# Router logits taken from the residual stream, with the norm applied per token afterwards

## The chip, the cores and the metric

The kernel runs on one core of a Trainium2 chip. The metric is device time in microseconds (us) of one execution. All arithmetic is fp32.

## The reference

Two consecutive layers of a hybrid trunk process 256 tokens (128 context tokens, called the prompt, and 128 latent tokens, called the sample) of width 1024. Layer 0 mixes with a bidirectional state-space scan beside windowed attention, layer 1 with gated linear attention. After each mixer comes a mixture of experts, and its router is what the change rewrites. Cut to that part:

```python
h = rms_norm(x, norm_ffn_w) * (1 + scale) + shift     # scale, shift: one vector per request group
g_logit = t @ w_rg + b_rg                             # t: the 256 rows of h; 4 expert groups
g_sel = argmax(g_logit)                               # first of the maxima
g_prob = softmax(g_logit)[g_sel]
e_logit = (t @ w_re + b_re)[:, g_sel, :]              # the 4 experts of that group
top_v, top_i = top_k(softmax(e_logit), 2)
combine = one_hot(g_sel) * (top_v / sum(top_v)) * g_prob     # (token, 16)
act = silu(t @ w_gate[e]) * (t @ w_up[e]) * combine[:, e]
out = sum over e of act @ w_down[e];  x = x + gate * out
```

The adaLN vectors (shift, scale, gate) are silu(c) @ w_ada + b_ada.

## The kernel before

The residual stream is xT, features on partitions: 8 tiles (KT = 8) of 128 features by 256 tokens; tokens 0 to 127 are the prompt (s = 0), 128 to 255 the sample (s = 1). The adaLN vectors lie in mods, whose columns 24 to 31 hold the FFN shift and 32 to 39 the FFN scale already folded with the norm weight. Each engine has its own instruction stream written by hand, and the streams meet only at counting semaphores; `step` on VectorE makes each small instruction wait for the one before it. An fp32 matmul shows as two instructions in the trace, a transpose (`turn`, line 461) as one. All other matmuls come from line 302.

**The router stage**, once per layer, runs as follows. VectorE adds the mixer's output to xT (`add_out`, line 1624, in layer 0; `residual`, line 1448, in layer 1). ScalarE squares each tile into hT (line 1112), TensorE averages the squares over features for all 256 tokens (`sums` in layer 0, `norm` in layer 1), ScalarE takes the square root (line 1115) and VectorE the reciprocal (line 1429). VectorE then scales hT tile by tile (line 1439) and ScalarE adds the shift (line 1122). TensorE multiplies the finished hT by the 20 router columns in four column groups of 32 (`narrow`), VectorE copies the four partial sums (`fold_copy`, line 1404) and TensorE adds them with the fold matrix. VectorE selects: a chain of small instructions from line 1755 to line 1787 gives the group, the two experts, their weights CMB and the selection SEL. TensorE counts each token's rank in its expert, VectorE writes the dispatch matrix DISP and the weighted one DISW (lines 1804 and 1806, 1024 columns each, two of each), TensorE transposes hT to token order, and ScalarE copies that into xtok (line 1315).

**The expert loop** takes the 16 experts in 8 pairs of 64 token slots each. `gather(0)` multiplies xtok by DISP; the result is copied in halves by ScalarE (line 1320) and VectorE (line 1814). Before pair 0, TensorE also transposes DISW in 16 pieces and ScalarE copies them to CT (line 1342). A pair then runs gate, up, the gather of the next pair, transposes of the activations (copied by ScalarE, line 1337), the scatter of the pair before, and down. The scatters of all pairs add into PSUM banks 4 to 7, which eight matmuls of 256 columns with a zero operand clear ahead of the loop.

Weights come by 1 MB transfers on the queue that SyncE issues, into six ring slots and six borrowed buffers; a slot is refilled when the matmul that last read it has signalled. In layer 0 the last eight pieces of w_ada (`ada(32)` to `ada(39)`) are multiplied inside the router stage: four before the router matmuls, four after. `ada_turn(5)` transposes their sum, `ada_mods(5)` on VectorE adds the bias.

## Time and profile before

| | us |
|---|---|
| median of three runs | 1083.6 (1081.25 to 1084.53) |
| the profiled execution's own time | 1084.59 |
| its span, first to last instruction | 1082.5 |
| mean granted TensorE clock, as a share of full | 0.948 |

The span is read from the trace of the profiled execution alone; 2.09 us of that execution lie outside it. In the rows below, PE is TensorE's matmuls, PEld its weight loads, DVE VectorE, ACT ScalarE, POOL GpSimd and SP SyncE. A timeline row gives start, duration, engine, line, operation, output and inputs by name, shapes, the count of instructions merged, and in brackets the idle time before with what ended it.

### The profile page before, as it was taken

The page shows a single profiled execution, that of the slowest core. Times are in us where ns is not written, and L with a number is a line of the kernel's source. Part 1 is how long each engine was busy: PE and PEld are TensorE (multiplying, and loading weights), DVE is VectorE, ACT ScalarE, POOL GpSimd, SP SyncE. Part 2 cuts the span into 40 slices and gives each one's busy share as a digit, 9 for nine tenths or more (in the row PEclk, how much of TensorE's full clock was granted, in tenths as well). Part 3 has the DMA queues.
Part 4 walks back from the last instruction along what each step waited for, and adds up shares of the span by engine and source line. Part 5 has one row for each costly group of instructions (what it writes and reads, how often), then busy time and mean ns, then how long its engine had stood idle before and what let it go on. Part 6 is the DMA issues. An engine that isn't in the chain of part 4 may idle for free.

```text
span 1082.5 us, 12931 instructions
## 1 busy us (share of the span) xinstructions
PE 1000.4 (92%) x5294; PEld 631.5 (58%) x5294; DVE 282.6 (26%) x578; ACT 201.8 (19%) x406; POOL 35.4 (3%) x35
## 2 busy tenths in 40 slices
PE   5899999999998999999996999779877999999994
PEld 2677757767775444444443888559746444444433
DVE  2456542343326000000004100470544000000003
ACT  2224231322214100000003101400132000000002
POOL 0602120000000000000000000000000000000000
PEclk9899999999999999999999999775898999999997
DMA  9986456585787799999996444010055999999960
GB/s 368 336 313 224 157 203 234 198 322 208 289 320 296 321 424 424 424 424 424 425 418 207 132 148 148 0 40 0 1 233 238 420 424 424 425 423 425 423 289 39
DMA packets 81665, 302.84 MB, mean 280 GB/s; under 512 B 5261, under 2 KB 49047, under 8 KB 50903
## 3 DMA queue, kind: packets, MB, share of 16 engines
q1 hardware_dynamic: 73808, 295.91, 69.3%
q10 hardware_dynamic: 7047, 5.49, 1.6%
q0 software_dynamic: 768, 0.83, 0.3%
q8 instruction: 32, 0.52, 0.2%
q14 instruction: 10, 0.08, 0.0%
HBM read 298.81 MB, written 3.41 MB: 279 GB/s over the span
## 4 chain that ended last, share of the span: by engine, by line
PE 88%; DVE 6%; ACT 2%; DMA 2%; issue 1%; SPq 1%; DVEq 0%; ACTq 0%
PE ps L302 86%; PE ps L461 2%; DMA conv<-in_w_ada_dram 2%; DVE rstd L1429 1%; DVE wide L1806 0%; DVE wide L1804 0%; SPq L320 0%; ACT L1115 0%; DVE conv L1702 0%; DVE hT L1439 0%; DVE hT L1435 0%; ACT hT L1122 0%; DVE wide L1677 0%; DVE wide L1676 0%; DVE wide L1695 0%
## 5 line engine op out<-in xcount | busy, mean ns | idle before, releaser
L302 PE MATMUL ps<-ring,wide 128*64 128x512 f32 x768 | 171.0, 594 | 1.5 <-ACT wide L1337 1.5
L302 PE MATMUL ps<-hT,ring 128*128 128x256 f32 x576 | 127.7, 381 | 0.0
L302 PEld LDWEIGHTS ps<-hT,ring 128*128 128x128 f32 x576 | 108.5, 190 | 19.7 <-issue 5.4
L302 PEld LDWEIGHTS ps<-ring,wide 128*64 128x64 f32 x768 | 53.7, 137 | 107.1 <-issue 105.1
L302 PE MATMUL ps<-conv,wide 128*64 128x512 f32 x384 | 112.6, 593 | 0.0
L302 PE MATMUL ps<-wide 128*128 (+4 forms) x512 | 85.7, 336 | 2.1 <-DVE wide L1818 1.6
L302 PEld LDWEIGHTS ps<-wide 128*128 128x128 f32 (+1 forms) x512 | 73.1, 188 | 11.4 <-DVE wide L1818 3.4
L302 PEld LDWEIGHTS ps<-conv,wide 128*64 128x64 f32 x384 | 35.7, 137 | 72.3 <-issue 72.3
L1826 DVE TENSOR_TENSOR wide<-wide,ps 128x512 f32<-128x512 f32 x16 | 16.8, 1052 | 213.1 <-PE ps L302 213.1
L302 PEld LDWEIGHTS ps<-wide,xtok 128*128 128x128 f32 x512 | 61.6, 201 | 17.7 <-issue 11.4
L302 PE MATMUL ps<-wide,xtok 128*128 (+1 forms) x512 | 64.7, 287 | 5.8 <-DVE wide L1806 5.8
L302 PE MATMUL ps<-zs,wide 128*64 128x512 f32 x128 | 57.5, 592 | 0.0
L302 PE MATMUL ps<-yatt,wide 128*64 128x512 f32 x128 | 57.5, 592 | 0.0
L302 PE MATMUL ps<-qT,wide 128*64 128x512 f32 x128 | 57.5, 592 | 0.0
L302 PE MATMUL ps<-yatt,ring 128*128 128x256 f32 x256 | 56.1, 380 | 1.0 <-DVE yatt L1738 1.0
L302 PE MATMUL ps<-ring,hT 128*128 128x256 f32 x256 | 56.1, 380 | 0.0
L302 PEld LDWEIGHTS ps<-yatt,ring 128*128 128x128 f32 x256 | 48.5, 190 | 8.0 <-issue 1.5
L1818 DVE COPY wide<-ps 128x512 f32<-128x512 f32 x16 | 11.1, 691 | 160.9 <-PE ps L302 160.9
L302 PEld LDWEIGHTS ps<-ring,hT 128*128 128x128 f32 x256 | 48.5, 190 | 7.8 <-ACT conv L1139 0.8
L302 PE MATMUL ps<-ring,csilu 128*32 128x512 f32 x352 | 44.2, 600 | 2.4 <-DMA ring<-in_w_ada_dram 1.3
L302 PEld LDWEIGHTS ps<-zs,wide 128*64 128x64 f32 x128 | 17.5, 137 | 36.5 <-issue 36.5
L1320 ACT ACTIVATE wide<-ps 128x512 f32<-128x512 f32 x16 | 9.6, 597 | 153.4 <-PE ps L302 153.4
(264 smaller groups left out, 993.5 us busy)
## 6 DMA issues: line engine op xcount, KB each, us to landing
ring<-in_w_down_exp_dram SPq DMA_DIRECT2D x64, 1024.0 KB, 12.9
conv<-in_w_gate_exp_dram SPq DMA_DIRECT2D x48, 1024.0 KB, 13.5
ring<-in_w_ada_dram SPq DMA_DIRECT2D x44, 1024.0 KB, 8.2
ring<-in_w_up_exp_dram SPq DMA_DIRECT2D x32, 1024.0 KB, 18.2
qT<-in_w_gate_exp_dram SPq DMA_DIRECT2D x16, 1024.0 KB, 16.0
zs<-in_w_up_exp_dram SPq DMA_DIRECT2D x16, 1024.0 KB, 15.9
yatt<-in_w_up_exp_dram SPq DMA_DIRECT2D x16, 1024.0 KB, 17.3
ring<-in_w_in_even_dram SPq DMA_DIRECT2D x14, 1024.0 KB, 6.8
```

What stands on the lines that cost most here:

```text
L302: return pe.matmul(out, lhsT, rhs, start=first, stop=last, skip_group_check=shared)
L461: return pe.transpose(out, in_, cst[0:n, IDENT, 0:n])
L1320: act.activation(W(1)[:, 0:512], ps[:, 0, :], ACT.Copy).then_inc(S("hg"), 1)
L1429: step(dve.reciprocal(rstd[:, 0, :], rstd[:, 0, :]))
L1818: dve.tensor_copy(YS[:, 512:1024], ps[:, 1, :]).then_inc(S("ys"), 1)
L1826: tt(rows_of(HACT), row_order(SIL), row_order(ps[:, 3, :]), ALU.mult).then_inc(S("hact"), 1)
```

## The change

The router's product is linear, so it is split. TensorE multiplies the raw xT by router weights scaled per request group (WRG, made by `router_weights`), and the shift by the plain router weights; both go into the four partial sums, and `router_norm` applies each token's norm factor to the 20 logits and adds the shift's part. The mean of squares is taken with the tokens on partitions (`stat`, two output columns), so that the square root and reciprocal cover four columns rather than 256. GpSimd multiplies xT by the scale into XG; VectorE multiplies XG by the norm factor of all tokens (broadcast by TensorE into PSUM) in two instructions; ScalarE adds the prompt's shift in eight instructions and GpSimd the sample's in two. In layer 0 the statistics and raw logits stand between and behind the last two output projections (`tail`).

VectorE selects the experts straight from the logits, ahead of the exponentials; SEL and the first two experts' part of DISP come first, the other dispatch columns and the weights after. The transposes of hT move ahead of the ranks, and the 16 transposes of DISW move into pair 0, half of them behind gate, half behind up; PE waits there for their copies. The `ada` pieces 32 to 39 are spread over the stage as `fill`; in layer 1 each `fill` unit is three 256-column matmuls with a zero operand into bank 7. The eight clearing matmuls go: the first scatter, in a pair 1 taken out of the loop, starts the sums. `ada_turn(5)` moves behind pair 0's gate. ScalarE takes one square root of a constant ahead of the squares of norms 1 to 4.

```diff
+                for k in range(KT):
+                    pool.wait_ge(S("x_ready"), (2 * l + 1) * KT + k + 1)
+                    pool.tensor_tensor(XG[:, k, :].rearrange("p (s t) -> p s t", s=NS), xT[:, k, :].rearrange("p (s t) -> p s t", s=NS),
+                                       mods[:, l, 32 + k, :][:, :, None].broadcast_to([P, NS, P]), ALU.mult).then_inc(S("xg"), 1)
+                for a in range(2):
+                    pool.wait_ge(S("h_mult"), 2 * l + a + 1)
+                    pool.tensor_tensor(hT[:, 4 * a:4 * a + 4, tk(1)], hT[:, 4 * a:4 * a + 4, tk(1)],
+                                       mods[:, l, 24 + 4 * a:28 + 4 * a, 1:2].broadcast_to([P, 4, P]), ALU.add).then_inc(S("h_sample"), 1)
...
+            def stat(l, k):
+                i = 2 * l + 1
+                pe.wait_ge(S("sq"), KT * i + k + 1)
+                for s in range(NS):
+                    last = mm(pe, ps[:, 0, 2 * s:2 * s + 2], hT[:, k, tk(s)], C(MEAN_D)[:, 0:2], k == 0 and s == 0, k == KT - 1, shared=True)
+                if k == KT - 1:
+                    last.then_inc(S("ss"), 1)
...
+            def raw_logits(l, k):
...
+                pe.wait_ge(S("x_ready"), KT * i + k + 1)
+                for s in range(NS):
+                    mm(pe, ps[32 * j:32 * j + 32, 3, tk(s)], WRG[:, s, k, :], xT[:, k, tk(s)], k < 4 and s == 0, k >= 4, shared=True)
+                last = mm(pe, ps[32 * j:32 * j + 32, 3, T:T + NS], wr[:, l, k, :], mods[:, l, 24 + k, :], False, k >= 4, shared=True)
+                if k == KT - 1:
+                    last.then_inc(S("parts"), 1)
...
+                def tail(k):
+                    stat(0, k)
+                    raw_logits(0, k)
...
-                sums(0)
-                sums(1)
+                tail(0)
+                tail(1)
                 out(6)
...
-                sums(7).then_inc(S("ss"), 1)
-                for i in range(32, 36):
-                    ada(i)
+                for k in range(4, KT):
+                    tail(k)
...
-                narrow(2 * l + 1, wr[:, l])
-                if l == 0:
-                    ada(36)
+                if l:
+                    for k in range(KT):
+                        stat(l, k)
+                        raw_logits(l, k)
+                def fill(i0, i1):
+                    for i in range(i0, i1):
+                        if l == 0:
+                            ada(i)
+                        else:
+                            for b in range(3):
+                                mm(pe, ps[:, 7, 0:T], C(IDENT), zero, True, True)
+                fill(32, 33)
...
-                for b in range(8):
-                    mm(pe, ps[:, 4 + b // 2, (b % 2) * T:(b % 2 + 1) * T], C(IDENT), zero, b % 2 == 0, True, shared=True)
-                if l == 0:
-                    ada_turn(5)
+                    mm(pe, ps[:, 4, 32 * s:32 * s + 32], PARTS2[:, tk(s)], fold[:, :], True, True)
+                pe.wait_ge(S("fold_bias"), l + 1)
+                mm(pe, ps[:, 4, 64:128], C(ONES), FOLDB, True, True).then_inc(S("logits"), 1)
+                fill(33, 34)
+                pe.wait_ge(S("rstd_tok"), l + 1)
+                for s in range(NS):
+                    last = mm(pe, ps[:, 5, tk(s)], tiny[:, RTOK + 2 * s:RTOK + 2 * s + 1].broadcast_to([P, P]), C(IDENT), True, True)
+                last.then_inc(S("rstd_all"), 1)
+                fill(34, 36)
+                for n, g in enumerate(TOK_ORDER):
+                    s, a = g // 2, g % 2
+                    if s:
+                        pe.wait_ge(S("h_sample"), 2 * l + a + 1)
+                    else:
+                        pe.wait_ge(S("h_prompt"), 8 * l + 4 * a + 4)
+                    for k in range(4):
+                        last = turn(ps[:, TOK_BANK[n], k * P:(k + 1) * P], hT[:, 4 * a + k, tk(s)])
+                    last.then_inc(S("htok_raw"), 1)
+                    if n == 1:
+                        fill(36, 37)
+                fill(37, 38)
...
+                mm(pe, ps[:, 6, 32:48], C(ONES), sel[1], False, True).then_inc(S("rank_raw"), 1)
+                fill(38, 39)
...
-                                  CT[:, bass.ds(i, 1), :], False, False, shared=True)
+                                  CT[:, bass.ds(i, 1), :], begin and m % 2 == 0, False, shared=True)
...
                     gate_or_up(2, x, base, wait, used)
                     if first:
-                        pe.wait_ge(S("ct"), 4 * l + 2)
+                        if l == 0:
+                            ada_turn(5)
+                        pe.wait_ge(S("dispw"), l + 1)
+                        turn_weights(0)
+                        turn_weights(1)
                     gate_or_up(3, x, base + 4, wait, used)
+                    if first:
+                        turn_weights(2)
+                        turn_weights(3)
...
                     last.then_inc(S("ht_raw"), 1)
+                    if begin:
+                        pe.wait_ge(S("mods"), 6)
                     if not first:
-                        scatter(i - 1)
+                        scatter(i - 1, begin)
...
+                def turn_weights(q):
+                    if q == 3:
+                        pe.wait_ge(S("ct"), 4 * l + 1)
+                    for i in range(4 * q, 4 * q + 4):
+                        last = turn(ps[:, CT_BANK[q], (i % 4) * P:(i % 4 + 1) * P], DISW[:, (i % 2) * D + (i // 2) * P:(i % 2) * D + (i // 2 + 1) * P])
+                    last.then_inc(S("ct_raw"), 1)
...
+                fill(39, 40)
                 pair(0, first=True)
-                with pe.Fori(1, PAIRS - 1) as i:
+                pair(1, begin=True)
+                with pe.Fori(2, PAIRS - 1) as i:
...
+                if i:
+                    act.activation(tiny[:, RMS:RMS + 1], eps[:, :], ACT.Sqrt).then_inc(S("sqrt_table"), 1)
...
+                if i % 2:
+                    act.wait_ge(S("sqrt_table"), i)
+                    act.activation(tiny[:, RMS:RMS + 4], ps[:, 0, 0:4], ACT.Sqrt, bias=eps[:, :]).then_inc(S("rms"), 1)
+                    for k in range(KT):
+                        act.wait_ge(S("h_mult"), i + k // 4)
+                        act.activation(hT[:, k, tk(0)], hT[:, k, tk(0)], ACT.Identity, bias=mods[:, i // 2, 24 + k, 0:1]).then_inc(S("h_prompt"), 1)
+                    return
...
+                for n, g in enumerate(TOK_ORDER):
+                    act.wait_ge(S("htok_raw"), 4 * l + n + 1)
+                    by_row = xtok[:, g // 2, :].rearrange("t (k b p) -> t b p k", k=KT, b=KT)[:, 4 * (g % 2):4 * (g % 2) + 4]
+                    act.activation(by_row, ps[:, TOK_BANK[n], :].rearrange("t (b p k) -> t b p k", b=4, k=KT), ACT.Copy).then_inc(S("htok"), 1)
...
+                    if first:
+                        for q in range(4):
+                            ct(q)
...
+                def ct(q):
+                    act.wait_ge(S("ct_raw"), 4 * l + q + 1)
+                    act.activation(W(0)[:, q * 512:(q + 1) * 512], ps[:, CT_BANK[q], :], ACT.Copy).then_inc(S("ct"), 1)
...
+            def router_weights(l):
+                for s in range(NS):
+                    last = tt(WRG[:, s], wr[:, l], mods[:, l, 32:40, s:s + 1].broadcast_to([P, KT, 32]), ALU.mult)
+                    if s == 0:
+                        step(last)
+                last.then_inc(S("wrg"), 1)
...
+            def router_norm(l):
+                dve.wait_ge(S("parts"), 2 * l + 2)
+                dve.tensor_copy(PARTS2, ps[:, 3, 0:T + NS]).then_inc(S("parts_copied"), 1)
+                dve.wait_ge(S("parts_copied"), 2 * l + 2)
+                step(ts(FOLDB[:, 0:32], fold[:, :], PARTS2[:, T:T + 1], None, ALU.mult))
+                ts(FOLDB[:, 32:64], fold[:, :], PARTS2[:, T + 1:T + 2], None, ALU.mult).then_inc(S("fold_bias"), 1)
+                dve.wait_ge(S("rms"), 2 * l + 2)
+                dve.reciprocal(tiny[:, RTOK:RTOK + 4], tiny[:, RMS:RMS + 4]).then_inc(S("rstd_tok"), 1)
+                dve.wait_ge(S("rstd_tok"), l + 1)
+                dve.wait_ge(S("logits"), l + 1)
+                lb, lg = t2(LBR, 20), t2(LG, 20)
+                step(tt(lb, ps[:, 4, 64:128].rearrange("p (s n) -> p s n", s=NS)[:, :, 0:20], br[:, l:l + 1, :].broadcast_to([P, NS, 20]), ALU.add))
+                for s in range(NS):
+                    step(stt(lg[:, s, :], ps[:, 4, 32 * s:32 * s + 20], tiny[:, RTOK + 2 * s:RTOK + 2 * s + 1], lb[:, s, :], ALU.mult, ALU.add))
+                dve.wait_ge(S("rstd_all"), l + 1)
+                for a in range(2):
+                    dve.wait_ge(S("xg"), 8 * l + 4 * a + 4)
+                    tt(hT[:, 4 * a:4 * a + 4, :], XG[:, 4 * a:4 * a + 4, :], ps[:, 5, 0:T][:, None, :].broadcast_to([P, 4, T]), ALU.mult).then_inc(S("h_mult"), 1)
...
+                dve.wait_ge(S("gy_raw"), 2)
+                router_weights(1)
...
-                fold_copy(2 * l + 2)
-                dve.wait_ge(S("logits"), l + 1)
+                router_norm(l)
...
                 step(dve.tensor_reduce(tiny[:, GMAX:GMAX + 2], lg[:, :, 0:4], AX.X, ALU.max))
...
                 first_of_max(t2(OHG, 4), lg[:, :, 0:4], t2(GMAX, 1))
...
+                step(tt(t2(EPR, 16).rearrange("p s (e g) -> p s g e", g=4), lg[:, :, 4:20].rearrange("p s (g e) -> p s g e", g=4),
+                        t2(OHG, 4)[:, :, :, None].broadcast_to([P, NS, 4, 4]), ALU.mult))
...
+                first_of_max(t2(OH1, 4), t2(EL, 4), t2(EMX, 1))
+                step(stt(t2(P2, 4), t2(OH1, 4), -HUGE, t2(EL, 4), ALU.mult, ALU.add))
+                step(dve.tensor_reduce(tiny[:, M2:M2 + 2], t2(P2, 4), AX.X, ALU.max))
+                first_of_max(t2(OH2, 4), t2(P2, 4), t2(M2, 1))
+                step(tt(t2(OH1, 4), t2(OH1, 4), t2(OH2, 4), ALU.add))
+                def of_group(dst, src):
+                    return tt(t2(dst, 16).rearrange("p s (g e) -> p s g e", g=4), t2(OHG, 4)[:, :, :, None].broadcast_to([P, NS, 4, 4]),
+                              t2(src, 4)[:, :, None, :].broadcast_to([P, NS, 4, 4]), ALU.mult)
+                of_group(SEL, OH1).then_inc(S("sel"), 1)
+                tt(t2(GEX, 4), lg[:, :, 0:4], t2(GMAX, 1).broadcast_to([P, NS, 4]), ALU.subtract).then_inc(S("g_sub"), 1)
+                tt(t2(EX, 4), t2(EL, 4), t2(EMX, 1).broadcast_to([P, NS, 4]), ALU.subtract).then_inc(S("e_sub"), 1)
+                dve.wait_ge(S("sel"), l + 1)
+                dve.wait_ge(S("rank_raw"), l + 1)
+                step(stt(tiny[:, RK:RK + 32], tiny[:, SEL:SEL + 32], -FAR, ps[:, 6, 0:32], ALU.mult, ALU.add))
...
+                def dispatch(e0, e1, s0, s1):
+                    return tt(DISP.rearrange("p (s e c) -> p s e c", s=NS, e=NE)[:, s0:s1, e0:e1],
+                              cst[:, IOTA, None, 0:CAP].broadcast_to([P, (s1 - s0) * (e1 - e0), CAP]).rearrange("p (s e) c -> p s e c", s=s1 - s0),
+                              t2(RK, 16)[:, s0:s1, e0:e1, None].broadcast_to([P, s1 - s0, e1 - e0, CAP]), ALU.is_equal)
+                def weighted(s):
+                    return tt(DISW[:, s * D:(s + 1) * D].rearrange("p (e c) -> p e c", e=NE), DISP[:, s * D:(s + 1) * D].rearrange("p (e c) -> p e c", e=NE),
+                              tiny[:, CMB + 16 * s:CMB + 16 * s + 16][:, :, None].broadcast_to([P, NE, CAP]), ALU.mult)
+                dispatch(0, 2, 0, NS).then_inc(S("disp"), 1)
+                step(dve.tensor_reduce(tiny[:, CNT:CNT + 1], ps[:, 6, 32:48], AX.X, ALU.max))
+                dve.tensor_copy(need[:, l:l + 1], tiny[:, CNT:CNT + 1]).then_inc(S("need"), 1)
+                for s in range(NS):
+                    step(dispatch(2, NE, s, s + 1))
...
+                step(tt(t2(LOC, 4), t2(OH1, 4), t2(EX, 4), ALU.mult))
+                step(dve.tensor_reduce(tiny[:, DEN:DEN + 2], t2(LOC, 4), AX.X, ALU.add))
...
+                step(of_group(CMB, LOC))
+                hg(l * PAIRS + 1)
+                dve.wait_ge(S("disp"), l + 1)
+                step(weighted(0))
+                weighted(1).then_inc(S("dispw"), 1)
                 if l == 0:
                     ada_mods(5)
```

WRG and FOLDB lie in W(5), XG in W(4); PARTS2 takes 258 columns of rstd; TOK_ORDER is (0, 2, 1, 3), CT_BANK is (4, 5, 6, 4). The loops of ScalarE and VectorE keep their form.

## Rows read from the trace of the kernel before

**Rows 1.** The page, its first part: busy us (share of the span) xinstructions.

```profile
PE 1000.4 (92%) x5294; PEld 631.5 (58%) x5294; DVE 282.6 (26%) x578; ACT 201.8 (19%) x406; POOL 35.4 (3%) x35
```

**Rows 2.** The chain that ended last, in order of time: start us, us, what.

```profile
587.89 1.28 ACT L1115
...
801.94 0.48 ACT rstd L1115
...
1068.15 1.28 ACT L1115
```

**Rows 3.** Timeline of layer 0's router and first experts, TensorE only.

```profile
310.13 7.07 PE L302 MATMUL ps<-yatt,ring 128*128 128x256 f32 x32
...
319.75 3.64 PE L302 MATMUL ps<-ring,csilu 128*32 128x512 f32 x32
...
337.87 0.95 PE L302 MATMUL ps<-cst,rstd 128*128 128x8 f32 x8
...
345.76 5.47 PE L302 MATMUL ps<-wide,xtok 128*128 128x128 f32 x32 [3.56 <-DVE wide L1806]
...
353.04 4.08 PE L302 MATMUL ps<-conv,wide 128*64 128x512 f32 x17
...
366.92 3.84 PE L302 MATMUL ps<-wide,xtok 128*128 128x128 f32 x32
```

**Rows 4.** Timeline of layer 1's router up to its first expert matmul.

```profile
795.39 5.25 DVE L1448 SCALAR_TENSOR_TENSOR xT<-ps,mods,xT 128x128 f32<-128x128 f32 x16 [16.70 <-PE ps L302]
...
796.69 5.15 PE L302 MATMUL ps<-hT,cst 128*128 128x256 f32 x16 [1.34 <-ACT hT L1112]
...
805.08 5.24 ACT L1122 ACTIVATE hT<-hT,mods 128x128 f32<-128x128 f32 x16 [2.67 <-DVE hT L1439]
...
812.05 3.70 PE L302 MATMUL ps<-rows,cst 128*128 128x256 f32 x16
812.25 0.20 DVE L1755 TENSOR_TENSOR tiny<-ps,br 128x40 f32<-128x40 f32 x1 [0.72 <-PE ps L302]
...
818.94 0.18 DVE L1787 TENSOR_TENSOR tiny<-tiny 128x16 f32<-128x16 f32 x1
...
819.17 1.29 PE L302 MATMUL ps<-tiny,cst 128*128 128x16 f32 x10 [3.42 <-DVE tiny L1787]
...
831.43 2.04 PE L461 MATMUL ps<-cst,wide 128*128 128x128 f32 x16
...
833.41 4.08 PE L302 MATMUL ps<-conv,wide 128*64 128x512 f32 x17
```

**Rows 5.** Timelines where GpSimd and VectorE work side by side, and not.

```profile
106.29 3.61 POOL L443 TENSOR_TENSOR conv<-cst,tiny 128x2048 f32<-128x2048 f32 x1 [9.51 <-PE ps L302]
...
147.45 0.61 POOL L451 COPY wide<-ckv 128x512 f32<-128x512 f32 x1
...
106.94 5.29 DVE L1510 TENSOR_TENSOR wide<-wide,tiny 128x1024 f32<-128x1024 f32 x2 [2.78 <-ACT wide L1152]
...
137.82 2.49 DVE L1510 TENSOR_TENSOR wide<-wide,tiny 128x1024 f32<-128x1024 f32 x2 [3.33 <-ACT wide L1152]
```

**Rows 6.** Groups by line and form: xcount | busy us, mean ns | idle before.

```profile
L1582 DVE TENSOR_TENSOR wide<-ps,cst 128x1024 f32<-128x1024 f32 x1 | 1.2, 1215 | 0.0
...
L1315 ACT ACTIVATE xtok<-ps 128x512 f32<-128x512 f32 x8 | 7.5, 1088 | 12.2 <-PE ps L461 12.2
...
L1342 ACT ACTIVATE wide<-ps 128x512 f32<-128x512 f32 x8 | 4.1, 608 | 0.0
```

**Rows 7.** Stretches: us, busy (x) of PE, PEld, DVE, ACT, POOL, granted clock, DMA share, GB/s.

```profile
730.00:757.00 27.00, 26.74 (x126) 26.55 (x125) 1.45 (x2) 0.00 (x0) 0.00 (x0) 0.50 0.00 1
...
806.80:810.00 3.20, 3.20 (x11) 0.91 (x10) 2.65 (x9) 3.20 (x11) 0.00 (x0) 0.50 1.00 422
...
827.20:830.70 3.50, 3.50 (x19) 3.50 (x19) 0.00 (x0) 0.00 (x0) 0.00 (x0) 0.52 0.01 2
```

**Rows 8.** The same view in the expert loop of layer 1, and near its end.

```profile
852.00:877.00 25.00, 24.70 (x131) 10.75 (x132) 1.82 (x3) 1.51 (x4) 0.00 (x0) 1.00 1.01 424
1046.00:1047.00 1.00, 1.00 (x6) 0.87 (x6) 0.00 (x0) 0.17 (x1) 0.00 (x0) 1.00 0.60 246
```

More of the change, by code:

```diff
@@ L283, in build @@
         P_EXP = [9, 18, 23, 28, 33, 38]
-        def ada_bank(unit):
-            return 3 if unit == 5 else 7
         def score_bank(g):
@@ L494, in ada_turn @@
                 for c in range(4):
-                    last = mm(pe, ps[:, ada_bank(unit), 8 * c:8 * c + 8], asum[:, c * P:(c + 1) * P], pick, True, True)
+                    last = mm(pe, ps[:, 7, 8 * c:8 * c + 8], asum[:, c * P:(c + 1) * P], pick, True, True)
                 last.then_inc(S("ada_turned"), 1)
@@ L904, in moe @@
+                fill(32, 33)
                 pe.wait_ge(S("parts_copied"), 2 * l + 2)
                 for s in range(NS):
-                    last = mm(pe, ps[:, 0, T + 32 * s:T + 32 * s + 32], PARTIAL[:, tk(s)], fold[:, :], True, True)
-                last.then_inc(S("logits"), 1)
-                if l == 0:
-                    for i in range(37, 40):
-                        ada(i)
-                pe.wait_ge(S("set_up"), SET_UP)
-                for b in range(8):
-                    mm(pe, ps[:, 4 + b // 2, (b % 2) * T:(b % 2 + 1) * T], C(IDENT), zero, b % 2 == 0, True, shared=True)
@@ L926, in moe @@
-                for g in range(4):
-                    if g == 1:
-                        pe.wait_ge(S("rank_read"), l + 1)
-                    if g == 3:
-                        pe.wait_ge(S("mods"), 6)
-                    for k in range(4):
-                        last = turn(ps[:, g, k * P:(k + 1) * P], hT[:, (g % 2) * 4 + k, tk(g // 2)])
-                    last.then_inc(S("htok_raw"), 1)
+                mm(pe, ps[:, 6, 0:16], C(LT), sel[0], True, True)
+                mm(pe, ps[:, 6, 16:32], C(ONES), sel[0], True, False)
@@ L971, in gather, with scatter, pair @@
                     last.then_inc(S("gathered"), 1)
-                def scatter(i):
+                def scatter(i, begin=False):
                     for m in range(KT):
                         last = mm(pe, ps[:, 4 + m // 2, (m % 2) * T:(m % 2 + 1) * T], YS[:, m * P:(m + 1) * P],
-                                  CT[:, bass.ds(i, 1), :], False, False, shared=True)
+                                  CT[:, bass.ds(i, 1), :], begin and m % 2 == 0, False, shared=True)
                     last.then_inc(S("scattered"), 1)
-                def pair(i, first=False, final=False):
+                def pair(i, first=False, final=False, begin=False):
                     def wait(n):
@@ L1075, in _ @@
             odd()
-            norm(3)
             moe(1)
@@ L1408, in ada_copy @@
                 dve.wait_ge(S("slot_used"), a_pos(unit * KT - 1) + 1)
-                dve.tensor_copy(asum, ps[:, ada_bank(unit), :]).then_inc(S("ada_copied"), 1)
+                dve.tensor_copy(asum, ps[:, 7, :]).then_inc(S("ada_copied"), 1)
             def ada_mods(i):
@@ L1792, in moe @@
-                last.then_inc(S("sel"), 1)
-                dve.wait_ge(S("sel"), l + 1)
+                step(of_group(CMB, LOC))
[3 more added lines that the diff above has]
+                weighted(1).then_inc(S("dispw"), 1)
                 if l == 0:
                     ada_mods(5)
-                dve.wait_ge(S("rank_raw"), l + 1)
-                step(stt(tiny[:, RK:RK + 32], tiny[:, SEL:SEL + 32], -FAR, ps[:, 1, 0:32], ALU.mult, ALU.add))
@@ L1865, in _ @@
             even()
-            norm(1)
             moe(0)
@@ L1869, in _ @@
             odd()
-            norm(3)
             moe(1)
```

127 lines of the change are left out of this document (43 added, 84 removed).

## The prediction

> **What bounds the kernel now.** I read the page first, then the chain of waits, then the two stretches in which the change works, instruction by instruction. The page is there to see that TensorE is busy for 92% of the span [rows 1]: where it works without a gap, only fewer matmuls help. The chain is TensorE nearly throughout and leaves it at the norms and routers, for squares, square roots, reciprocals and VectorE's small steps. Those are the places where a reordering pays. Three links are 1 us pieces that are easy to overlook: at 587.89 and 1068.15 a table load stands on the chain ahead of the square root, 1.28 us each; at 801.94 the square root of layer 1's router has none [rows 2].
>
> In layer 0 the last output projection runs from 310.13 to 317.2, and the first gate matmul starts at 353.04: 35.8 us for one router [rows 3]. In layer 1 the first averaging matmul starts at 796.69 and gate at 833.41: 36.7 us [rows 4]. Inside, VectorE's 34 steps from 812.25 to 819.12 come at 0.20 each, and TensorE stands until they end [rows 4].
>
> The expert loop itself is TensorE at full rate with transfers at 424 GB/s beside it [rows 8], so I ask below whether transfers hold the loop once it starts early.
>
> **Prices.** A matmul with a full set of weights and few columns is two instructions of 0.12 (eight in 0.95); one of 128 columns also 0.12 an instruction (32 in 3.84); an ada unit 0.9 (four in 3.64) [rows 3]. A 256-column filler matmul is two instructions of 0.23 (16 in 3.70), so three of them, one fill of layer 1, take 1.4; 16 transposes take 2.0 [rows 4].
>
> A tail, stat plus raw logits of one k, is four small instructions (0.48), four of 128 columns on 32 weights, for which the nearest row is again 0.12 (0.48), and two of two columns on 32 weights, which no row shows: between nothing and 0.12 each, so a tail is 0.96 to 1.20. I take 1.0, as so few columns stream by.
>
> GpSimd takes 3.61 for 2048 columns of two inputs and 0.61 for a 512-column copy [rows 5]. By columns its 512-column add is 0.90, with a fixed start perhaps 1.1; I take 1.0. An XG piece of 256 columns is then about 0.5, under the 0.66 that residual takes per tile (16 in 5.25 [rows 4]), so XG keeps up.
>
> **Layer 0.** Four tails stand ahead of out(6) and out(7) instead of four averaging matmuls of 0.44 (32 instructions in 7.07 [rows 3]), so the last projection ends 2.3 late, at 319.5. Four more tails end at 323.5. Then, on TensorE: ada(32) 0.9, fold and bias 0.75 (six instructions), ada(33) 0.9, the broadcast of the norm factor 0.5, handing over 0.1: VectorE's two multiplies start at 326.7. VectorE's copy, bias scaling and short reciprocal hide under the first ada and the fold; without that cover they cost about 1. The square root now runs on four columns with its table loaded before; it is ready while the raw logits end. The multiplies are 1.22 each (a 1024-column instruction with a PSUM operand takes 1215 ns [rows 6]): 329.15.
>
> Selection waits behind them. I count 20 steps to SEL at 0.20: 4.0. One delay comes on top. GpSimd's second add starts when the second multiply ends, and VectorE's comparison with two SBUF inputs meets it. The rows show such a meeting: two VectorE instructions that take 2.49 alone took 5.29 beside a GpSimd instruction that ran from 106.29 to 109.90; they lost what was left of it [rows 5]. Here 1.0 less one step of 0.2 leaves 0.8 to 0.9; the bounds are nothing, if the add is out of the way, and the whole 1.1. I take 0.9: SEL at 334.1.
>
> Meanwhile TensorE has two ada units, 16 transposes and two more units, 5.6 in all, from 326.6; they wait on ScalarE's shifts (four at 0.33, from 16 in 5.24 [rows 4]) and the adds, and still end near 333. Ranks take 1.25 (ten instructions in 1.29 [rows 4]). ada(38) 0.9 covers the ranks' readout and the first dispatch piece, some 0.75. ScalarE's copies to token order, 0.94 apart at 1088 ns each [rows 6], are done by 334.2. The gather is 3.85 at full clock, where before it took 5.47 after TensorE had idled [rows 3]. ada(39) 0.9 covers the two copies of the gather. Gate starts at 341.1 rather than 353.04: 11.9 early.
>
> Pair 0 gives some back: 16 transposes inside it (2.0), ada_turn(5) (0.95 [rows 3]), and a wait for the last weight copy, 0.61 on ScalarE [rows 6] and a handing over: 0.75. Together 3.7; before, gate to the next gather was 13.9 and held none of it. VectorE's weighted columns (two of 1.22 behind its gather copy) are ready long before gate's 7 us end. Layer 0 gains 8.2.
>
> The queue: ada(38) and ada(39) now load only once ada(32) and ada(33) are multiplied, at 324.4 and 326.1, and are needed at 335 and 340; the loads behind them on SyncE's queue wait for ada(34) to ada(39) and are for up's second half and down, more than 7 us after gate. I price that at nothing; were the cover gone, each late load would cost its 2.5 us at 424 GB/s [rows 8].
>
> **Layer 1.** The tails start at 796.69 with the first square and cost 8 x 1.0, as the tiles come every 0.66: 804.7, where the averages before ended at 801.84. Then fill 1.4, fold and bias 0.75, fill 1.4, broadcast 0.5, 0.1: the multiplies start at 808.85, end at 811.3; 0.9 and 4.0 give SEL at 816.2 (before: 819.12). TensorE's fills and transposes (7.6) end at 816.4 and so add 0.2. Ranks 1.25, fill 1.4, gather 3.85, fill 1.4: gate at 824.3 instead of 833.41. Less 2.0 and 0.75 in pair 0, layer 1 gains 6.3. The router weights fit into the 16.7 that VectorE waits before residual [rows 4].
>
> **Elsewhere.** The early square root moves the table loads at 587.89 and 1068.15 into ScalarE's wait for the last scatter: 2 x 1.28 = 2.6. The Trainium skill's page "ScalarE: Activation LUTs" (What ACT_TABLE_LOAD costs) gives a drain on top of the load, 2.66 us for a switch; by it this term would be an estimated 5.3 and the time 2.7 lower. This trace shows the load alone, so the measurement decides.
>
> The clearing matmuls were hidden behind selection and are worth nothing on the path. Pair 1 unrolled changes no work.
>
> **Sum.** 8.2 + 6.3 + 2.6 = 17.1, off the profiled execution's own 1084.6: 1067.5. That execution is 1.0 above the median of the three runs, which is within their spread.
>
> **Bounds.** Tails of 0.96 or 1.20 move the sum by -0.5 or +2.8 (12 of them on the path, four more replacing averages). No GpSimd delay: -1.8. What no row shows is a VectorE instruction with one PSUM operand beside GpSimd: if XG also held up residual, by up to 0.45 a tile, the tails would end about 1.0 later in layer 1 and 0.5 in layer 0. The Trainium skill's page "SBUF — State Buffer" (Who interferes with whom) says that a VectorE instruction with at most one SBUF input does not contend; by that this end falls away and the sum stays, and no run here shows it yet.
>
> **Rivals.**
>
> *TensorE at half clock in the tails.* The granted clock fell to 0.50, the 1.2 GHz level, after TensorE had stood or nearly stood, and matmuls there take nearly twice as long: 806.8 to 810 and 827.2 to 830.7 in this very stage [rows 7]. A tail streams few columns, and from 730 to 757 TensorE stayed at 0.50 although it was busy all the time, with 64- and 128-column matmuls [rows 7]. Against it: out(7) and out_project run at full clock right before. If half of the tails run so, +3 to +6: 1070.5 to 1073.5. Chance 0.25.
>
> *GpSimd holds VectorE more.* XG slows residual (+1.5), adds and pieces come dearer (+1 to +3): 1070 to 1072; from shortage of rows I give 0.12, with late hand-overs that reach 1078 in its tail.
>
> *The change doesn't deliver:* transfers set the expert loop, and an early start only lengthens waits for them; then only the 2.6 stays, 1082, no change that shows. The loop's transfers run at full share, and the last ends near 1046.6 with down still ahead [rows 8]. Against it: the refills start with pair 0's first gate matmuls and so come early too. Chance 0.04.
>
> *Slower: layer 1's fills at half clock.* They are real matmuls on TensorE's path. If the clock stays at 0.50 from the first tail to gate, the 27.5 us of the plan become about 51, as a matmul of few columns takes 0.21 there (126 in 26.7 [rows 7]): gate at 848, and with the 2.75 of pair 0 layer 1 loses 17.7, so 1084.6 - 8.2 - 2.6 + 17.7 = 1091.5. It decides once some 17 us of layer 1's work run at half. Against it: both half-clock stretches of this stage ended within 3.5 us [rows 7], and fills are the shape that ran at 0.23. Chance 0.04.
>
> **How the numbers follow.** The forecast (1064 to 1070) has 0.49, a better one 0.06. The range is 1061 to 1075: the forecast, most of the better case, the half-clock tails, some of GpSimd's; it leaves out under 2 in 10. Faster by over 0.3% (3.3 us, about what three runs can tell from no change) is 0.92, within it 0.04, slower 0.04.
>
> **What would show it.** Gate at 11 to 12 us earlier from out(7)'s start in layer 0, 9 earlier from residual in layer 1; gate to the next gather 2.8 to 3.7 longer; SEL about 5 us after the multiplies' end; no table load between averages and square root in norms 2 and 4; the gather at 3.85. Tails at 1.7 each or a granted clock of 0.50 over them would make the forecast wrong, as would VectorE's multiplies waiting for XG.

## The result and the profile after

The changed kernel takes 1076.0 us (median of six runs, 1075.2 to 1078.4) against 1083.1: a ratio of 0.9938, 95% interval 0.9923 to 0.9953. It is faster, by 7 us where 16 to 17 were forecast, and outside the range of 1061 to 1075 by one microsecond. Its profiled execution took 1075.83 us with a span of 1073.6, so 8.8 us less than that of before; 0.9 of these arise ahead of the first router, as shown below.

Part 1 of the page after (busy us, share of the span, instructions) answers to [rows 1]:

```profile
PE 1008.4 (94%) x5418; PEld 645.4 (60%) x5418; DVE 277.8 (26%) x556; ACT 196.5 (18%) x394; POOL 49.4 (5%) x55
```

TensorE is busy for 8 us more in a span that is 9 us shorter. Some of that is new work. The rest must be the same work done more slowly, which a busy share alone cannot tell.

**Layer 0.** Timeline after, TensorE, VectorE and GpSimd (start us, us, engine line op); it answers to [rows 3]:

```profile
285.82 14.08 PE L307 MATMUL ps<-yatt,ring 128*128 128x256 f32 x64
...
319.97 0.61 PE L307 MATMUL ps<-cst,hT 128*128 128x2 f32 x4
320.51 0.62 PE L307 MATMUL ps<-xT,wide 128*32 128x128 f32 x4
320.97 0.20 PE L307 MATMUL ps<-mods,wr 128*32 128x2 f32 x2
321.10 0.61 PE L307 MATMUL ps<-cst,hT 128*128 128x2 f32 x4
...
326.85 2.35 DVE L1546 TENSOR_TENSOR hT<-wide,ps 128x1024 f32<-128x1024 f32 x2 [0.88 <-PE ps L307]
328.15 2.17 POOL L472 TENSOR_TENSOR hT<-hT,mods 128x512 f32<-128x512 f32 x2 [6.93 <-DVE hT L1546]
329.31 1.04 DVE L1852 TENSOR_TENSOR tiny<-tiny 128x8 f32<-128x8 f32 x1
...
333.84 0.19 DVE L1875 TENSOR_TENSOR tiny<-tiny 128x32 f32<-128x32 f32 x1
...
341.07 4.08 PE L307 MATMUL ps<-conv,wide 128*64 128x512 f32 x17
...
358.85 3.84 PE L307 MATMUL ps<-wide,xtok 128*128 128x128 f32 x32 [0.74 <-ACT wide L1416]
```

The first line is the output projections out(4) and out(5), which stand ahead of the first tail in both kernels. Before, they start 0.86 us later:

```profile
286.68 14.08 PE L302 MATMUL ps<-yatt,ring 128*128 128x256 f32 x64
```

From 319.97 on, three rows in a row are one tail, 1.13 us from its start to the next tail's (321.10). Gate starts at 341.07 instead of 353.04 and the next gather at 358.85 instead of 366.92 [rows 3], 8.1 us earlier. But 0.86 of that was there at out(4) already; over the traces of the kernels with the change that start lies anywhere between 284.0 and 287.5, and the one before lies within that, so it is no gain of the change. Counted from out(4), gate comes 11.1 us earlier, pair 0 gives 3.9 back, and layer 0 keeps 7.2.

**Layer 1.** The same view, which answers to [rows 4]:

```profile
786.11 5.25 DVE L1552 SCALAR_TENSOR_TENSOR xT<-ps,mods,xT 128x128 f32<-128x128 f32 x16 [15.90 <-PE ps L307]
787.01 5.04 POOL L468 TENSOR_TENSOR wide<-xT,mods 128x256 f32<-128x256 f32 x8 [456.69 <-DVE xT L1552]
787.34 0.61 PE L307 MATMUL ps<-cst,hT 128*128 128x2 f32 x4 [1.28 <-ACT hT L1175]
...
788.47 0.77 PE L307 MATMUL ps<-cst,hT 128*128 128x2 f32 x4
...
794.20 1.02 PE L307 MATMUL ps<-cst,hT 128*128 128x2 f32 x4
...
796.19 1.02 PE L307 MATMUL ps<-cst,hT 128*128 128x2 f32 x4
...
802.17 2.93 PE L307 MATMUL ps<-rows,cst 128*128 128x256 f32 x6
...
804.90 0.90 PE L307 MATMUL ps<-fold,rstd 128*128 128x32 f32 x4
...
805.96 1.51 PE L307 MATMUL ps<-rows,cst 128*128 128x256 f32 x6
...
822.73 4.08 PE L307 MATMUL ps<-conv,wide 128*64 128x512 f32 x17
...
839.62 3.84 PE L307 MATMUL ps<-wide,xtok 128*128 128x128 f32 x32 [0.74 <-ACT wide L1416]
```

The last line is the second gather, with which pair 0's share ends. Before, it is

```profile
847.29 3.84 PE L302 MATMUL ps<-wide,xtok 128*128 128x128 f32 x32
```

And the stretches of that stage (us, busy and instructions of PE, PEld, DVE, ACT, POOL, granted clock, DMA share, GB/s):

```profile
786.20:787.00 0.80, 0.00 (x0) 0.00 (x0) 0.77 (x3) 0.12 (x1) 0.00 (x0) 1.00 0.00 0
...
787.80:788.60 0.80, 0.80 (x9) 0.77 (x9) 0.77 (x3) 0.55 (x2) 0.79 (x2) 1.00 0.89 317
788.60:789.40 0.80, 0.80 (x6) 0.75 (x7) 0.77 (x4) 0.42 (x1) 0.77 (x2) 0.61 0.90 379
...
804.60:805.40 0.80, 0.80 (x6) 0.71 (x4) 0.00 (x0) 0.00 (x0) 0.00 (x0) 0.50 0.98 410
805.40:806.20 0.80, 0.80 (x5) 0.80 (x6) 0.00 (x0) 0.00 (x0) 0.00 (x0) 0.72 1.01 430
```

The first tail runs like those of layer 0 (787.34 to 788.47). In the second the granted clock falls from 1.00 to 0.50, the 1.2 GHz level, and comes back only at 805.4 to 806.2. In between a tail takes 1.99 us (794.20 to the next at 796.19), the first fill 2.73 up to the fold (802.17 to 804.90), and TensorE shows as busy throughout. Gate starts 36.6 us after residual, where before it was 38.0 [rows 4]; pair 0 then gives back more than that, and the second gather comes 53.5 us after residual instead of 51.9.

**The norms.** Timeline of ScalarE in norm 4, to which the last of [rows 2] answers: the table load now runs beside the last scatter and ends 10 us ahead of the square root.

```profile
1049.15 1.28 ACT L1172 ACT_TABLE_LOAD   x1
...
1060.51 0.47 ACT L1185 ACTIVATE rstd<-ps,eps 128x256 f32<-128x256 f32 x1 [1.03 <-PE ps L307]
```

What that is worth can be read from residual to the reciprocal. Norm 2 before, then after (timelines of VectorE):

```profile
581.35 5.25 DVE L1448 SCALAR_TENSOR_TENSOR xT<-ps,mods,xT 128x128 f32<-128x128 f32 x16 [4.94 <-issue]
...
589.76 1.75 DVE L1429 RECIPROCAL rstd<-rstd 128x256 f32<-128x256 f32 x1 [3.16 <-ACT rstd L1115]
```

```profile
573.27 5.25 DVE L1552 SCALAR_TENSOR_TENSOR xT<-ps,mods,xT 128x128 f32<-128x128 f32 x16 [4.94 <-issue]
...
580.40 1.75 DVE L1505 RECIPROCAL rstd<-rstd 128x256 f32<-128x256 f32 x1 [1.88 <-ACT rstd L1185]
```

8.41 us became 7.13, and the same stretch of norm 4 went from 8.57 (1061.45 to 1070.02) to 7.30 (1053.79 to 1061.09): 1.28 and 1.27.

### The profile page after: what moved, and what is told of

It is laid out like the page before. It is cut to its first block, busy times and chain, and to the rows that moved or that the text cites. A ratio compares the mean times of both kernels' runs of the same rounds, so it can differ in the third digit from the quotient of the medians.

```text
span 1073.6 us, 13152 instructions
## 1 busy us (share of the span) xinstructions
PE 1008.4 (94%) x5418; PEld 645.4 (60%) x5418; DVE 277.8 (26%) x556; ACT 196.5 (18%) x394; POOL 49.4 (5%) x55
## 4 chain that ended last, share of the span: by engine, by line
PE 89%; DVE 5%; ACT 2%; DMA 2%; issue 1%; SPq 0%; DVEq 0%; ACTq 0%
PE ps L307 87%; PE ps L482 2%; DMA conv<-in_w_ada_dram 2%; DVE hT L1546 0%; SPq L325 0%; DVE rstd L1505 0%; DVE conv L1807 0%; DVE hT L1511 0%; DVE tiny L1852 0%; DVE wide L1796 0%; DVE wide L1795 0%; DVE wide L1800 0%; ACT wide L1416 0%; DVE xT L1552 0%; DVE wide L1933 0%
## 5 line engine op out<-in xcount | busy, mean ns | idle before, releaser
L307 PEld LDWEIGHTS ps<-wide,xtok 128*128 128x128 f32 x512 | 58.4, 192 | 12.6 <-issue 9.7
L307 PE MATMUL ps<-wide,xtok 128*128 (+1 forms) x512 | 61.3, 278 | 1.5 <-ACT wide L1416 1.5
L1925 DVE COPY wide<-ps 128x512 f32<-128x512 f32 x16 | 11.1, 692 | 160.9 <-PE ps L307 160.9
L468 POOL TENSOR_TENSOR wide<-xT,mods 128x256 f32<-128x256 f32 x16 | 9.7, 614 | 626.0 <-DVE xT L1552 456.7
```

The lines of the kernel that those rows point to most:

```text
L307: return pe.matmul(out, lhsT, rhs, start=first, stop=last, skip_group_check=shared)
L468: pool.tensor_tensor(XG[:, k, :].rearrange("p (s t) -> p s t", s=NS), xT[:, k, :].rearrange("p (s t) -> p s t", s=NS), mods[:, l, 32 + k, ...
L1925: dve.tensor_copy(YS[:, 512:1024], ps[:, 1, :]).then_inc(S("ys"), 1)
```

## The experiments

The question is what brought the clock down in layer 1, and whether the rest of the sum holds. Times are medians; the kernel before read 1082.7 to 1083.8 beside them.

### The tails, the standstill, or what runs beside them

TensorE stands still for 1.28 us ahead of layer 1's tails, and the tails stream few columns. Theory A blames the tails, theory C the standstill, rival B the engines and transfers beside them.

**One wide matmul in each tail.** `zero` is a tile of zeros; bank 2 is free here.

```diff
                     for k in range(KT):
+                        mm(pe, ps[:, 2, 0:T], C(IDENT), zero, True, True)
                         stat(l, k)
                         raw_logits(l, k)
```

> One 256-column matmul of zeros (0.46 us at full clock) is put ahead of each of layer 1's eight tails. Theory A, the clock falls because the tails stream few columns: the clock stays at 1.00 or recovers, a tail is back at 1.0 us, and although 3.7 us of work are added the tails end about 4 us earlier and the first fill costs 1.4 instead of 2.9: about 1070.5 us, 5 to 6 less than the changed kernel. Rival B, the tails are slow for another cause (VectorE, ScalarE, GpSimd or the transfers beside them): the added matmuls only cost, 4 us at full or 7 us at half clock: 1080 to 1083 us.

1071.6 us: more work, less time, and in its trace a granted clock of 1.00 in every stretch of the stage. Rival B as written falls, for the same engines and transfers run beside it. But the first added matmul also cut the standstill to 0.85 us, so A and C are not yet apart. One of its six executions took 1081.0, at a mean granted clock of 0.947 where the others have 0.956 to 0.960; it has no trace, and why stays open.

**The standstill filled, the tails as they are.**

```diff
+                    for b in range(3):
+                        mm(pe, ps[:, 2, 0:T], C(IDENT), zero, True, True)
                     for k in range(KT):
                         stat(l, k)
                         raw_logits(l, k)
```

> Three 256-column matmuls of zeros (1.4 us) fill TensorE's standstill of 1.28 us between layer 1's last output projection and the first tail; the tails themselves are unchanged. Theory C, the standstill is what brings the clock down: no half clock in the tails, gate some 8 us earlier, about 1068 us. Theory A, the tails bring it down by themselves: the fall to 0.50 comes in the same stretch or up to some us later, tails at 2.0 us for most of the row: 1073 to 1077 us.

1067.5 us, ratio 0.9849 (0.9836 to 0.9862): 8.5 us less than the changed kernel from 1.4 us of zeros. Its timeline and a stretch of it, in the columns of above:

```profile
785.74 1.46 PE L307 MATMUL ps<-rows,cst 128*128 128x256 f32 x6
785.94 5.25 DVE L1554 SCALAR_TENSOR_TENSOR xT<-ps,mods,xT 128x128 f32<-128x128 f32 x16 [15.91 <-PE ps L307]
...
787.18 0.61 PE L307 MATMUL ps<-cst,hT 128*128 128x2 f32 x4
...
796.19 1.56 PE L307 MATMUL ps<-rows,cst 128*128 128x256 f32 x6
...
797.59 0.53 PE L307 MATMUL ps<-fold,rstd 128*128 128x32 f32 x4
...
798.20 1.51 PE L307 MATMUL ps<-rows,cst 128*128 128x256 f32 x6
...
814.97 4.08 PE L307 MATMUL ps<-conv,wide 128*64 128x512 f32 x17
...
831.86 3.84 PE L307 MATMUL ps<-wide,xtok 128*128 128x128 f32 x32 [0.74 <-ACT wide L1418]
```

```profile
794.00:796.00 2.00, 2.00 (x19) 1.95 (x19) 0.00 (x0) 0.24 (x1) 0.00 (x0) 1.00 1.01 422
```

Eight unchanged tails now run at 1.00 in 9.0 us (787.18 to 796.19), with transfers at 422 GB/s beside them, and gate starts 29.0 us after residual (785.94). So here the tails alone do not bring the clock down, and the transfers don't either. Nor does the standstill alone: the kernel before stands still for 1.34 us at the same place [rows 4], then multiplies 256 columns at a time, and its clock there reads 1.00:

```profile
798.00:800.00 2.00, 2.00 (x7) 0.96 (x8) 1.90 (x8) 1.25 (x3) 0.00 (x0) 1.00 0.99 414
```

**The same in layer 0, with and without a standstill.** All eight tails of layer 0 are put behind out(7); the second kernel also has the line marked with two plus signs.

```diff
-                tail(0)
-                tail(1)
                 out(6)
-                tail(2)
-                tail(3)
                 out(7)
-                for k in range(4, KT):
++               pe.wait_ge(S("x_ready"), 2 * KT)
+                for k in range(KT):
                     tail(k)
```

> Layer 0: all eight tails stand in one row behind the last output projection instead of two, two and four; TensorE does the same work and never stands still ahead of them. Theory A, a long row of tails brings the clock down by itself: part of the row at 2.0 us a tail, 2 to 4 us more, 1078 to 1080 us. Theory C, only a standstill ahead of them does: tails at 1.03 throughout, within 0.7 us of the changed kernel's 1076.

> Layer 0: all eight tails in one row behind the last output projection, as in the run before, but the first now waits until the whole residual stream is written, a standstill of about 1.6 us that layer 0 did not have. A standstill ahead of a row of tails brings the clock down: a good part of the row and the work behind it at half clock, 1.6 + 4 to 8 us: 1081 to 1085 us. The fall in layer 1 comes from something else there (its transfers, GpSimd, the residual): only the 1.6 us are added, 1077.5 us.

Without the wait 1074.4 us, with it 1085.1 (ratio to the kernel before 1.0015, 1.0002 to 1.0027). First the row without the wait (the start of its first tail, and the stretch over all eight), then the row with it (timeline, and one stretch):

```profile
314.38 0.50 PE L307 MATMUL ps<-cst,hT 128*128 128x2 f32 x4
```

```profile
314.40:323.00 8.60, 8.60 (x81) 8.36 (x83) 1.31 (x4) 0.97 (x3) 1.23 (x2) 1.00 0.65 246
```

```profile
316.57 0.61 PE L307 MATMUL ps<-cst,hT 128*128 128x2 f32 x4 [1.47 <-DVE xT L1725]
...
321.40 1.02 PE L307 MATMUL ps<-cst,hT 128*128 128x2 f32 x4
...
323.40 1.02 PE L307 MATMUL ps<-cst,hT 128*128 128x2 f32 x4
...
352.00 4.08 PE L307 MATMUL ps<-conv,wide 128*64 128x512 f32 x17
```

```profile
324.00:326.00 2.00, 2.00 (x11) 1.81 (x12) 0.00 (x0) 0.00 (x0) 0.00 (x0) 0.50 0.00 0
```

Eight tails in a row hold 1.00. With 1.47 us of standstill ahead they fall to 0.50 in the second, tails of 2.0 us (321.40 to 323.40), and gate comes at 352.0 instead of 341.0. From 324 to 326 the clock is at 0.50 while VectorE, ScalarE, GpSimd and the transfers do nothing at all: rival B is out.

The traces of all runs say the same of layer 1: in the seven kernels that leave 1.04 to 1.28 us of standstill there, the clock falls in the tails, and in the five that fill it, it holds through them. So the standstill ahead of the narrow row is what costs the clock in layer 1. Two limits go with that. It is not the only way: one trace, shown with the cut fills below, has a shorter fall behind narrow matmuls with no standstill at all. And it may not happen every time: two of the six executions of the row without the wait took 1069.8 and 1070.1 us at a mean granted clock of 0.956, where the traced one has 0.948, though layer 1 has its standstill in them too. They have no trace, so whether the clock held there is open.

**Work of the kernel's own in the standstill.** `bias_logits` is the tail's last matmul, the shift vector times the router weights, as a function of its own; layer 1 calls it for all k ahead of the first tail.

```diff
+                    for k in range(KT):
+                        bias_logits(l, k, True)
                     for k in range(KT):
                         stat(l, k)
                         raw_logits(l, k)
```

> Layer 1: the sixteen two-column matmuls of the shift vector with the router weights, two in each tail, are moved ahead of the first tail, into TensorE's standstill of 1.28 us (they need nothing of the residual stream). If any work in the standstill keeps the clock up, thin work too: tails of 0.83 us at full clock, 8.4 us from the clock and some 1.4 us from the shorter tails: 1066 us. If only streaming matmuls do (the zeros of the run before): the clock falls to 0.50 as in the changed kernel, tails 1.75 us: 1073 to 1075 us.

1073.7 us (1068.2 to 1074.8), and in the trace the clock falls. The expectation took the sixteen instructions to fill the standstill; as a row they take only 0.31 us, so 1.04 us of it is left. Whether narrow work that fills it would do was therefore not told.

### The table loads

```diff
-                if i:
+                if i % 2:
                     act.activation(tiny[:, RMS:RMS + 1], eps[:, :], ACT.Sqrt).then_inc(S("sqrt_table"), 1)
...
-                    act.wait_ge(S("sqrt_table"), i)
+                    act.wait_ge(S("sqrt_table"), i // 2 + 1)
```

> The early square root is taken out of norms 2 and 4, so their table loads stand behind the averages again. The term of 2.6 us in the sum is right: 1078.6 us. If the loads had been hidden by something else: 1076.

1071.6 us, where both readings said 1076 or more. Six executions lie between 1069.2 and 1078.3, those of the changed kernel between 1075.2 and 1078.4: the spread between executions is larger than the term. In its trace (1075.7) the clock falls in layer 1's tails as well, but comes back sooner: residual to the second gather takes 52.0 us instead of 53.5. Four of the other executions have a mean granted clock of 0.955 to 0.960 instead of 0.951 and took 1069.2 to 1071.7; what the clock did in them no trace shows, nor why moved table loads should change it. A kernel whose clock falls is no scale for 2.6 us, so the edit was repeated on the one whose clock holds.

> The run with the filled standstill (1067.5 us, clock steady in the router), with the early square root taken out of norms 2 and 4 again. The term of 2.6 us is right: 1070.1 us. The loads are hidden by something else: 1067.5. That the kernel without both edits read lower than the changed one would then have been the clock falling later in some executions.

1070.2 us against 1067.5: 2.7 for the two loads. The kernel before read 1082.7 beside the one and 1083.8 beside the other; as ratios to it (0.9884, 0.9868 to 0.9901, and 0.9849) the two loads are 3.8 us, with some 2 either way. The run agrees with the 2.6 and settles its size only roughly; the norms' own stretches above give 1.28 and 1.27.

### The fills and GpSimd's adds

> Layer 1's seven fills (three 256-column matmuls of zeros each) are gone; the computation is whole. If the fills earn their time: without them the clock stays at 0.50 from the tails to gate, rank 2.2 us instead of 1.3, the first gather 5.5 to 7.4 instead of 3.7, first gate matmuls at half: 1077 to 1081 us. If they don't: SEL comes 2 us earlier, rank, gather and gate lose at most what the three fills on the path took: 1073 to 1076 us.

1074.7 us (the three lines of `fill` for layer 1 become a `pass`). In the trace the granted clock is 0.50 from the tails to the gather, which takes 6.24, and yet the run is 1.3 below the changed kernel (ratio 0.9912, 0.9897 to 0.9926): behind a fallen clock the fills earned nothing.

> The standstill filled as before, and all seven fills of layer 1 gone. If the fills earn nothing once the tails run at full clock: SEL 2.5 us earlier, rank and gather at full clock, 1063 to 1065 us. If they hold the clock from the fold to gate: half clock in transposes, rank and gather, gather 5.5 or more instead of 3.7, 1068 to 1072 us.

1068.2 us, ratio 0.9860 (0.9844 to 0.9877), beside 0.9849 with fills. The tails hold 1.00; then TensorE stands still for 2.98 us while VectorE multiplies, and the clock falls there:

```profile
802.75 3.67 PE L482 MATMUL ps<-cst,hT 128*128 128x128 f32 x16 [2.98 <-ACT hT L1184]
...
810.53 5.88 PE L307 MATMUL ps<-wide,xtok 128*128 128x128 f32 x32 [0.82 <-DVE wide L1893]
```

So the fills do hold the clock in this stretch (gather 3.73 with them), and spend about what they save. Next come fewer of them, together with the shift matmuls and two wide ones in the standstill:

```diff
-                            for b in range(3):
+                            for b in range({32: 1, 33: 0, 34: 2, 35: 2, 36: 3, 37: 2, 38: 2, 39: 2}[i]):
                                 mm(pe, ps[:, 7, 0:T], C(IDENT), zero, True, True)
```

> Layer 1's standstill holds the sixteen shift matmuls (0.3 us) and two 256-column matmuls of zeros (0.96 us), the tails lose their shift matmuls (0.13 each), and the fills are cut to 1, 0, 2, 2, 3, 2, 2 and 2 matmuls. If the filled standstill is all that the clock needs: full clock throughout; 1.0 from the tails, about 0.9 from the first fill, 1.0 from the second, 0.4 each from the last two, against the 1067.5 of the run with the standstill filled alone: 1064 us. If the cut fills let the clock fall behind the tails: 1067 to 1071.

1067.0 us (1065.1 to 1067.4), ratio 0.9854 (0.9838 to 0.9871). In the profiled execution, the 1065.1, the clock holds and gate starts 26.6 us after residual (785.58 to 812.19) instead of 29.0: 2.4 us, where the parts expected add up to 3.7. The tails gave 0.3 of their 1.0, as one without its shift matmuls still takes 1.09 (786.83 to 787.92). The other three read 1.5 to 2.3 more at a mean granted clock of 0.954 to 0.956 instead of 0.959. Where it fell in them is open. The gain over the simpler edit is not resolved. The same cut fills without the two wide matmuls:

> As the run with the shift matmuls ahead, and layer 1's seven fills cut from three matmuls each to 1, 0, 2, 2, 3, 2 and (last) 2, 2 before and behind the ranks and the gather. If the clock holds: about 0.9 less before the fold, 1.0 before the multiplies, 0.4 each behind rank and gather, 2 to 2.7 in all against the run with full fills: 1063 to 1064 us. If the fills were what held the clock: half clock somewhere between tails and gate, 1066 to 1070 us.

1071.7 us: in the trace the clock falls in layer 1's tails again. The same trace has a fall in layer 0, where this kernel does exactly what the changed one does. TensorE never stands still there; behind out(5) come eight matmul instructions of eight columns and two tails, 3.0 us of narrow work, and then out(6). Its timeline and two stretches:

```profile
300.98 8.86 PE L307 MATMUL ps<-yatt,ring 128*128 128x256 f32 x32
```

```profile
299.00:301.00 2.00, 2.00 (x20) 1.94 (x20) 0.58 (x3) 0.74 (x2) 1.18 (x2) 1.00 0.98 414
302.00:304.00 2.00, 2.00 (x6) 1.56 (x6) 0.00 (x0) 0.00 (x0) 0.00 (x0) 0.50 1.03 426
```

out(6) takes 8.86 instead of the changed kernel's 7.17, 1.7 us lost. Ten other traces have the same row, and the clock holds at 1.00 in all of them; why it fell in this one is open.

> The standstill filled as before, and GpSimd's two adds of the shift are cut to the first sample token (the shift of the other 127 is left out). If VectorE's first comparison is held up by the second add: it takes 0.17 instead of 1.04 us and SEL comes 0.87 earlier in both layers, but TensorE's own plan lets only about 0.5 of it through, in layer 0: 1067.0 us. If the 1.04 has another cause, it stays.

One execution of 1068.1, which says nothing about 0.5 us; the timeline of layer 0 does:

```profile
330.68 0.19 DVE L1854 TENSOR_TENSOR tiny<-tiny 128x8 f32<-128x8 f32 x1
```

The first comparison takes 0.19 instead of 1.04, and gate comes 15.2 us after the logits' first step instead of 15.8.

## Why the prediction was right and wrong

**Layer 0 was right but for the size of a tail.** By the clock of the trace the forecast looks exact: multiplies at 326.7 and 326.85, their end at 329.15 and 329.2, SEL at 334.1 and 334.03, gate at 341.1 and 341.07, gain 8.2 and 8.1. That closeness is luck, for the changed kernel's execution was 0.86 us ahead when the stage began. Counted from out(4), gate is won by 11.1 instead of 11.9, pair 0's share is 3.9 instead of 3.7, and the gain is 7.2. A tail is 1.13 instead of 1.0, inside its bounds of 0.96 to 1.20, and eight of them cost 1.0 more, which accounts for the shortfall at gate. The two-column matmuls on 32 weights are not the cause, as a tail without them still takes 1.09.

**GpSimd was right.** VectorE's first comparison waits out the second add (1.04, and 0.19 without it): a delay of 0.85 where 0.9 was taken. XG does not slow residual (5.25 beside it, 5.25 before), and the second multiply takes its 1.2 beside the first add. The Trainium skill's page "SBUF — State Buffer" (Who interferes with whom) says that a VectorE instruction with two SBUF inputs contends with a GpSimd instruction that reads SBUF, and that one with a single SBUF input does not; the traces agree on both sides. The rival that GpSimd holds VectorE more is out.

**The table loads were right**: 2.6 forecast, 1.28 and 1.27 in the two norms. The Trainium skill's page "ScalarE: Activation LUTs" (What ACT_TABLE_LOAD costs), with its drain, would have had an estimated 5.3; the traces bear out the load alone.

**The expert loop** keeps its pace of 28.41 us a pair in both traces, and from layer 1's second gather to the end the changed kernel is 1.3 us shorter, which is norm 4's table load. So what the routers win reaches the end: transfers do not take it back.

**Layer 1 was wrong, in one step**: "The tails start at 796.69 with the first square and cost 8 x 1.0". The clock fell in the second of them, and they cost 14.8. At full clock they cost 9.0, as in the kernel with the filled standstill; that 1.0 is the size of a tail again, and the other 5.8 are the clock. From the first tail to gate the changed kernel takes 35.4 us and the one with the filled standstill 27.8. The 7.6 between them are the 5.8 in the tails, 1.3 in the first fill (2.73 against 1.40) and 0.45 from the fold to the second fill (1.06 against 0.61). From residual to the second gather, layer 1 loses 1.6 instead of gaining 6.3 (53.5 us after, 51.9 before); with the standstill filled it takes 45.9 and gains 6.0.

With that one step put right the kernel reads 1067.5, the forecast to the digit, and the digit is luck. The forecast was taken off 1084.6; beside this run the kernel before read 1083.8, so the gain is 16.3 of the 17.1 forecast. By stages of its trace it is 7.2 of 8.2 in layer 0, 6.0 of 6.3 in layer 1 and 2.1 of 2.6 in norms 2 and 4; another 0.9 came between norm 2's reciprocal and residual in layer 1, where the forecast has no term.

The mechanism was among the rivals, with a chance of 0.25 and a price of 3 to 6 us, and both were too low. The chance was low because the text argued that the output projections run at full clock right before. They do, but between them and the first tail lies a standstill, and it stands in [rows 4] as the 1.34 us that TensorE waited for ScalarE's first square. It cost nothing in the kernel before, as wide matmuls followed. In layer 0 no such wait precedes the tails, and there the argument held in every trace without a wait but one. The price counted half of the tails and left out the fill and the fold behind them.

**The fall of the fills to half clock**, the slower rival, came for the first fill only; the clock was back by the second. Two sums near it are off by their own terms, without consequence: its 848 and the 2.75 make a loss of 17.3, not 17.7, and sixteen tails of 0.96 or 1.20 would move the time by -0.6 or +3.2, not -0.5 or +2.8.

## What to carry to other kernels

When matmuls of many columns are replaced by matmuls of few, look at what stands directly ahead of them: a wait that cost nothing before can now cost the clock for the whole row, and TensorE shows as fully busy while it does, so read the granted clock by stretches. Three cheap wide matmuls in that wait were worth 8.5 us here, more than the whole change had brought. Measure small terms on a version whose clock holds: on one whose clock falls, putting 2.6 us of table loads back read as 4.4 us gained. And before you compare starts in two traces, look where a stage that both share begins: here 0.9 us of a "gain" was there ahead of the change.

## What was not expected of the hardware

A standstill of 1.3 to 1.5 us followed by wide matmuls, and a row of narrow matmuls without a standstill, each left the granted clock at 1.00 (the kernel before; both rows without a wait). Together they brought it to 0.50 for 10 us and more in every trace that has them, in either layer, with transfers running or not. Narrow matmuls alone were not always harmless: in one trace of eleven, 3.0 us of them were enough for a short fall. And sixteen two-column matmul instructions on 32 weights take 0.31 us in a row of their own; two of them in each tail take 0.13 from start to start, but a tail without them is only 0.04 shorter.
